# RWKV chunk stage: 25 separate blocks with a hardware loop become one straight program per engine

**Trace summary.** The page is one execution under the profiler, slowest core; times in us unless marked ns, Lnnn a source line. Parts: engine busy times, 40 slices in busy tenths (PEclk is TensorE's granted clock), DMA queues, the critical chain, the costliest instruction groups (busy, mean ns, idle before and its releaser), DMA issues. The chain is left out here.

```text
span 5916.5 us, 91336 instructions
## 1 busy us (share of the span) xinstructions
PE 4642.3 (78%) x32848; PEld 2606.7 (44%) x32848; DVE 3252.4 (55%) x7082; ACT 1582.6 (27%) x4481; POOL 1619.8 (27%) x1404
## 2 busy tenths in 40 slices
PE   8699788887657888787887887588864887878876
PEld 1244788887434333333433332254633433333332
DVE  0333555554437666666666665473334666666664
ACT  0102333332013333332333333212411333323332
POOL 0000000000004444444444445200000544444453
PEclk9799999999779999999999999898777999999999
DMA  8434222223858999999999999732225999999998
GB/s 342 153 106 143 79 67 67 74 77 90 266 199 346 419 410 419 403 418 419 399 419 400 419 399 420 297 113 83 73 108 205 413 419 404 420 403 420 406 420 344
DMA packets 548658, 1697.81 MB, mean 287 GB/s; under 512 B 69282, under 2 KB 345042, under 8 KB 378708
## 3 DMA queue, kind: packets, MB, share of 16 engines
q0 software_dynamic: 184320, 1342.26, 55.0%
q1 hardware_dynamic: 309204, 312.50, 16.2%
q10 hardware_dynamic: 54656, 36.81, 2.0%
HBM read 1587.52 MB, written 103.96 MB: 286 GB/s over the span
## 5 line engine op out<-in xcount | busy, mean ns | idle before, releaser
L2167 PE MATMUL pe_sum<-pe_ring,pe_spread 128*128 128x512 f32 x5120 | 2385.4, 611 | 685.1 <-ACT pe_spread L2227 604.6
L2106 POOL DMA_INDIRECT pe_ring<-in_experts,pe_chosen x1280 | 1564.5, 1222 | 2906.2 <-PE pe_sum L2167 1509.2
L2354 DVE CUSTOM_DVE_ANT_0 pe_junk<-pe_ring,pe_h 128x1024 f32<-128x1024 f32 x1280 | 1567.6, 1225 | 1117.7 <-DMA pe_ring<-in_experts,pe_chosen 1044.1
L2167 PEld LDWEIGHTS pe_sum<-pe_ring,pe_spread 128*128 128x128 f32 x5120 | 937.7, 192 | 2004.4 <-issue 991.9
L2219 ACT ACTIVATE pe_ge<-pe_dots 128x2 f32<-128x2 f32 x640 | 130.2, 203 | 2162.8 <-DVE pe_dots L2354 2162.6
L2227 ACT ACTIVATE pe_spread<-ident,pe_w 128x128 f32<-128x128 f32 x1280 | 443.9, 394 | 59.3 <-ACT pe_w L2222 1.2
L2138 PEld LDWEIGHTS pe_pq<-pe_hT,pe_wq 128*128 128x128 f32 x2560 | 319.7, 198 | 109.6 <-issue 70.8
L2138 PE MATMUL pe_pq<-pe_hT,pe_wq 128*128 128x128 f32 x2560 | 319.2, 281 | 38.0 <-DMA pe_hT<-scratch_h_feat 38.0
L2222 ACT ACTIVATE pe_w<-pe_prob,pe_ge 128x1 f32<-128x1 f32 x1280 | 307.0, 287 | 21.0
L898 POOL COPY rk_value<-rk_raw 128x256 f32<-128x256 f32 x24 | 9.6, 400 | 1042.6 <-POOLq L62 601.7
L635 PE MATMUL pj_ps<-pj_w,pj_xm 128*128 128x512 f32 x512 | 219.9, 592 | 0.0
(11 more groups left out here) (294 smaller groups left out, 5136.0 us busy)
## 6 DMA issues: line engine op xcount, KB each, us to landing
ada_w<-in_ada_w SPq DMA_DIRECT2D x24, 2048.0 KB
rk_raw<-scratch_parts SPq DMA_DIRECT2D x48, 512.0 KB, 4.8
scratch_parts<-pj_o SPq DMA_DIRECT2D x42, 512.0 KB, 3.7
pe_ring<-in_experts,pe_chosen POOLq DMA_INDIRECT x1280, 17.5
pe_wq<-in_peer_wq SPq DMA_DIRECT2D x16, 1024.0 KB, 13.7
scratch_mb<-rk_mbo SPq DMA_DIRECT2D x48, 256.0 KB, 3.1
gc_w<-in_gla_w_in SPq DMA_DIRECT2D x24, 512.0 KB, 4.4
rs_map<-scratch_mb SPq DMA_DIRECT2D x22, 512.0 KB, 9.3
```

The source lines that it names most:

```text
L2106: pool.indirect_dma_start(ring[j % RING][:, :], None, table, bass.IndirectOffsetOnAxis(ap=chosen[:, j:j + 1], axis=0)).then_inc(gathered[j ...
L2167: last = pe.matmul(sums[half][:, :], spread_w[o % DIAGS][:, :], ring[o % RING][:, D + half * 512:D + half * 512 + 512], start=(o == 0), st ...
L2354: dve.tensor_tensor_reduce(junk[:, :], ring[j % RING][:, 0:D], h[:, :], 1.0, 0.0, ALU.mult, ALU.add, dots[:, j:j + 1]).then_inc(dotted, 1)
```

**Old kernel.**

| What | Value |
| --- | --- |
| median of 3 runs | 5920.55 us |
| profiled execution | 5918.71 us, span 5916.5 us |
| TensorE (PE) busy | 4642.3 us, 78% of the span |
| VectorE (DVE) busy | 3252.4 us, 55% |
| ScalarE (ACT) busy | 1582.6 us, 27% |
| window 600 to 1424 us: PE busy, mean granted clock | 725.78 of 824.00 us, 0.96 |
| same window: DVE, ACT busy; share of the DMA engines | 448.98 us, 277.65 us; 0.25 |
| load of `rk_raw` (512 KB), issue to landing, median | 4.8 us |

**Computes.**

```python
def rwkv7_scan(r, w, k, v, kk, b, s0):
    def step(s, inp):
        r_t, w_t, k_t, v_t, kk_t, b_t = inp
        sa = jnp.einsum("bhvk,bhk->bhv", s, kk_t)
        s = s * w_t[:, :, None, :] - sa[..., None] * b_t[:, :, None, :] + v_t[..., None] * k_t[:, :, None, :]
        y = jnp.einsum("bhvk,bhk->bhv", s, r_t)
        return s, y
    xs = tuple(jnp.moveaxis(t.astype(jnp.float32), 1, 0) for t in (r, w, k, v, kk, b))
    s, y = lax.scan(step, s0, xs)
    return jnp.moveaxis(y, 0, 1), s

# rwkv7_mixer, for d in 0, 1 (f flips the time axis for d = 1)
yc, sc = rwkv7_scan(*[f(t) for t in _rwkv7_step_inputs(ctx, d)], s0)
yl, _ = rwkv7_scan(*[f(t) for t in _rwkv7_step_inputs(lat, d)], sc)
```

**Modification.** Each engine runs one program over n = -1 to 23 inside one block; the loop, the barriers between units and the clearing of semaphores between them are gone. Semaphores count on through all units, so every wait has a target that grows with n. The loads have one semaphore for each of the two buffers, and so have the stores. What a barrier had covered is now an explicit wait for each buffer: SyncE loads unit n + 2 once unit n has been summed, its values placed and its bonus made; TensorE turns the tiles of unit n in the bank order 2, 0, 1, 3 and waits ahead of each bank for its last reader of unit n - 1. The load of unit 0 moves from the setup block to the start of the straight program, together with that of unit 1. The arithmetic and the order of operations inside a unit are otherwise kept. In the diff below the bodies whose only edit is the wait target are left out.

```diff
                 for hh in range(2):
                     sp.dma_start(diag[hh * C:hh * C + C, :], t["ident"][0:C, 0:C]).then_inc(loaded, 16)
-                for h in range(H):
-                    sp.dma_start(raws[0][:, :, h, :], parts[:, h].rearrange("j p n -> p j n")).then_inc(loaded, 16)
-                sp.dma_start(vecs_sb[0][:, :, :, :].rearrange("p j h n -> p (j h n)"),
-                             vecs[0:1].rearrange("o j h n -> o (j h n)").broadcast_to([P, 2 * H * P])).then_inc(loaded, 16)
-                sp.wait_ge(loaded, 80)
+                sp.wait_ge(loaded, 32)
...
-        def step(solve, prep, n):
-
-            b, q = solve, prep
-            first = solve is None or (isinstance(n, int) and n == 0)
-            last_two = isinstance(n, int) and n >= n_all - 2
-            own, others = (sems[0], sems[1]) if b == 0 else (sems[1], sems[0])
-            (loaded, bn_ready, kd_ready, summed, exp_done, made, placed, tidied, widened, turned, feat_act, feat_dve, crossed,
-             masked, p_turned, p_moved, started, lv_mm, lv_moved, power_mm, run_mm, power_moved, run_added, solved_mm, solved_act, solved_dve,
-             final_mm, written, stored) = own
-            with nc.Block() as block:
-
-                @block.sync
...
-                    for sem in others:
-                        sp.sem_clear(sem)
-                    if not last_two:
-                        l = 1 - q
-                        for h in range(H):
-                            sp.dma_start(raws[l][:, :, h, :], parts[:, bass.ds((n + 2) * H + h, 1)].rearrange("j o p n -> p (j o) n")
-                                         ).then_inc(loaded, 16)
-                        sp.dma_start(vecs_sb[l][:, :, :, :].rearrange("p j h n -> p (j h n)"),
-                                     vecs[bass.ds(n + 2, 1)].rearrange("o j h n -> o (j h n)").broadcast_to([P, 2 * H * P])
-                                     ).then_inc(loaded, 16)
-                    if b is not None:
-                        sp.dma_start(bonus[bass.ds(n * H, H)].rearrange("h p n -> p h n"),
-                                     bons[b][:, :, :].rearrange("p (h a) n -> p h (a n)", h=H)).then_inc(stored, 16)
...
-                    if n_stored:
-                        sp.wait_ge(stored, 16 * n_stored)
-                    if not last_two:
-                        sp.wait_ge(loaded, 48)
...
-        step(None, 0, -1)
-        step(0, 1, 0)
-        with nc.Fori(0, n_all // 2 - 2) as m:
-            step(1, 0, m * 2 + 1)
-            step(0, 1, m * 2 + 2)
-        step(1, 0, n_all - 3)
-        step(0, 1, n_all - 2)
-        step(1, None, n_all - 1)
-        with nc.Block() as clearing:
-            @clearing.sync
-            def _(sp):
-                for sem in sems[1]:
-                    sp.sem_clear(sem)
...
+        def steps(eng, step):
+
+
+            for n in range(-1, n_all):
+                step(eng, n, n % 2, (n + 1) // 2)
+
...
+            def load(sp, l, at):
+                for h in range(H):
+                    sp.dma_start(raws[l][:, :, h, :], parts[:, bass.ds(at * H + h, 1)].rearrange("j o p n -> p (j o) n")
+                                 ).then_inc(loaded[l], 16)
+                sp.dma_start(vecs_sb[l][:, :, :, :].rearrange("p j h n -> p (j h n)"),
+                             vecs[bass.ds(at, 1)].rearrange("o j h n -> o (j h n)").broadcast_to([P, 2 * H * P])
+                             ).then_inc(loaded[l], 16)
+
+            def store(sp, o, n):
+                sp.wait_ge(written_dve, n * 4 + 4)
+                for hh in range(2):
+                    for d in range(2):
+                        sp.dma_start(rt[bass.ds(n * H, H), hh, d * HD:(d + 1) * HD].rearrange("h p n -> p h n"),
+                                     rtos[o][hh * HD:hh * HD + HD, d * H:(d + 1) * H, :]).then_inc(out_stored[o], 16)
+                sp.wait_ge(written_act, n * 3 + 3)
+                sp.dma_start(y0[bass.ds(n * H, H)].rearrange("h p n -> p h n"), yos[o][:, :, :]).then_inc(out_stored[o], 16)
+                for h in range(H):
+                    sp.dma_start(mb[bass.ds(n * H + h, 1)].rearrange("o d c p n -> p (o d c) n"),
+                                 mbos[o][:, 2 * h:2 * h + 2, :, :, :].rearrange("p d c m n -> p (d c) (m n)")).then_inc(out_stored[o], 16)
+
+            def sync_step(sp, n, b, used):
+                if known(n, lambda n: n < 0):
+                    load(sp, 0, 0)
+                    load(sp, 1, 1)
+                    return
+                sp.wait_ge(tidied, n * 5 + 5)
+                if not known(n, lambda n: n >= n_all - 2):
+                    sp.wait_ge(summed, n + 1)
+                    sp.wait_ge(placed, n * PLACED + 1)
+                    load(sp, b, n + 2)
+                sp.dma_start(bonus[bass.ds(n * H, H)].rearrange("h p n -> p h n"),
+                             bons[b][:, :, :].rearrange("p (h a) n -> p h (a n)", h=H)).then_inc(bon_stored[b], 16)
+                if not known(n, lambda n: n == 0):
+                    store(sp, 1 - b, n - 1)
+
             @block.sync
             def _(sp):
-                sp.wait_ge(stored, 16 * store(sp, stored, 1, n_all - 1))
+                steps(sp, sync_step)
+                store(sp, (n_all - 1) % 2, n_all - 1)
+                for o in range(2):
+                    sp.wait_ge(bon_stored[o], 16 * n_all // 2)
+                    sp.wait_ge(out_stored[o], OUTS * n_all // 2)
+
+            def pool_step(pool, n, b, used):
+                if known(n, lambda n: n == n_all - 1):
+                    return
+                p, q = n + 1, 1 - b
+                pool.wait_ge(loaded[q], used * 48 + 48)
+                if not known(n, lambda n: n <= 0):
+                    pool.wait_ge(final_mm, n * 4)
+                pool.tensor_copy(values[q][:, :, :], raws[q][:, 2, :, :]).then_inc(placed, 1)
+                pool.wait_ge(made, p * 6 + 1)
+                for kk, (d, hh) in enumerate(bank_units):
+                    pool.tensor_copy(zs[q][:, 2 * kk:2 * kk + 2, 0, :], toks[q][:, 5, d, :, hh * HD:(hh + 1) * HD]
+                                     ).then_inc(placed, 1)
+
+            @block.gpsimd
+            def _(pool):
+                steps(pool, pool_step)
+
+            def prepare_vector(dve, p, q, n, used):
...
+                dve.wait_ge(loaded[q], used * 48 + 48)
+                if not known(n, lambda n: n < 0):
+                    dve.wait_ge(made, p * 6)
+                    dve.wait_ge(tidied, p * 5)
+                    dve.wait_ge(widened, p)
+                dve.scalar_tensor_tensor(kds, rate, -1.0, wide(flat(vec[:, 0, :, :])), ALU.add, ALU.mult
...
+                if not known(n, lambda n: n <= 0):
+                    dve.wait_ge(final_mm, n * 4)
+                    dve.wait_ge(placed, n * PLACED)
...
+            def vector_step(dve, n, b, used):
+                side = iter(()) if known(n, lambda n: n == n_all - 1) else prepare_vector(dve, n + 1, 1 - b, n, used)
+                if not known(n, lambda n: n < 0):
+                    if not known(n, lambda n: n == 0):
+                        dve.wait_ge(written_dve, n * 4)
+                    for _ in range(2):
+                        next(side, None)
+                    for kk in (2, 3):
+                        dve.wait_ge(turned, n * 16 + 4 * VECTOR_TURNED[kk])
+                        dve.tensor_copy(feat[:, kk, :, :].rearrange("p a n -> p (a n)"), solve_banks[kk][:, :]
...
+            TURN_ORDER = (2, 0, 1, 3)
+            VECTOR_TURNED = {kk: TURN_ORDER.index(kk) + 1 for kk in range(BK)}
...
+            def scalar_step(sc, n, b, used):
+                side = iter(()) if known(n, lambda n: n == n_all - 1) else prepare_scalar(sc, n + 1, 1 - b, n)
+                if not known(n, lambda n: n < 0):
+                    if not known(n, lambda n: n == 0):
+                        sc.wait_ge(written_dve, n * 4 - 2)
+                    for kk in (0, 1):
+                        sc.wait_ge(turned, n * 16 + 4 * VECTOR_TURNED[kk])
+                        sc.activation(feat[:, kk, :, :].rearrange("p a n -> p (a n)"), solve_banks[kk][:, :], ACT.Copy
...
+            def prepare_tensor(pe, p, q, n, used):
+
+                raw = raws[q]
+                pe.wait_ge(loaded[q], used * 48 + 48)
+                if not known(n, lambda n: n < 0):
+                    pe.wait_ge(exp_done, p * 5)
+                if not known(n, lambda n: n <= 0):
+                    pe.wait_ge(written_dve, n * 4 - 2)
+                    pe.wait_ge(written_act, n * 3)
...
+            def tensor_step(pe, n, b, used):
+                if known(n, lambda n: n < 0):
+                    prepare_tensor(pe, 0, 0, n, used)
+                    return
+                tok, z, V = toks[b], zs[b], values[b]
+                pe.wait_ge(made, n * 6 + 6)
+                for kk in TURN_ORDER:
+                    d, h = pairs[kk]
+                    if not known(n, lambda n: n == 0):
+                        if kk == 2:
```

(175 more changed lines are left out.)

388 lines of the change are left out of this document (132 added, 256 removed).

**After the run.** Change in run time: -0.84%.

The kernel takes 5869.85 us, the median of 4 runs (5865.26 to 5875.49), against 5921.8 us before in the same comparison: a ratio of 0.9916, 95% interval 0.9904 to 0.9928. It is faster by 52 us where 70 us were forecast. The profiled execution spans 5867.1 us against 5916.5 us, 49.4 us less.

The account below looks back on a forecast made before the run. TensorE was taken to set the chunk stage's pace, busy 725.78 of 824.00 us. Savings of 50 + 3 + 18 - 3 + 2 = 70 us gave 5850 us, range 5836 to 5872.

Parts of the forecast that it names:

- nine jumps back, entry and exit of the loop: Chunk stage's loop: each of nine jumps costs TensorE 5 to 6 us, about 50 in all; entry and exit some 3.
- 23 barriers: Boundaries between units: removing what remains there, idleness included, saves 0.8 us for each of 23, 18 us in all.
- start of the stage: Unit 0's load, no longer hidden, delays the first matmul some 6 us; about 3 return, so 3 us are lost.
- end of the stage: End of the chunk stage: the change saves perhaps 2 us there.
- None of the new waits should hold TensorE: Unit boundaries: buffers' last readers end before or during the transposes, loads are issued half a unit or more ahead.
- The way to the other side: Straight-line instructions of 24 units arrive too slowly for TensorE; 6 us of stalls a unit give about 5990 us; slower 0.03.

**Why the prediction was only partly right.**

The forecast was 5850 us, 70 us less than before, and the kernel takes 5869.85 us, 52 us less (ratio 0.9916, 0.9904 to 0.9928). The direction was right, and one term of the sum failed.

| Term | forecast, us | measured, us |
| --- | --- | --- |
| nine jumps back, entry and exit of the loop (removed alone) | 53 | 47.5 |
| 23 barriers (removed after that, with the loads now in mid-unit) | 18 | 3.5 |
| start of the stage | -3 | -4.0 |
| end of the stage | 2 | 2.5 |
| sum | 70 | 49.5, spans differ by 49.4 |

- **Main cause of the gain.** It is the loop's jump back, not the barriers. With the loop alone written out and every barrier kept, the kernel took 5875.3 us (ratio 0.9931, 0.9914 to 0.9948), and the 23 units ran from first to last in 752.7 us instead of 800.2. At each of nine jumps TensorE had stood idle for 4.3 to 4.7 us, and then ran sixteen transposes in 3.4 to 3.7 us instead of 1.9 to 2.0. Around the end of such a stretch its granted clock was at the lower of its two levels, 1.2 GHz (TensorE idle from 785.0 to 789.3 us, clock 0.50 from 787.6 to 794.2, then 1.00 to 859.0); the window across a jump had 0.95 on average, that of a unit without one 1.00. The Trainium skill, "Runtime: NRT & Kernel Launch", section "Instruction fetch mechanics", says that a taken branch to a place outside the two blocks of instructions that the engine holds makes it fetch its target before it can go on; the idle stretches here agree, at 4.3 to 4.7 us.
- **The step that failed: "None of the new waits should hold TensorE", with 18 us for the 23 boundaries.** The term measured 3.5 us. The waits are indeed free: transposes follow the last matmuls of the unit before with no gap. But the prediction took loads that are issued half a unit or more ahead as safe, because it asked only whether they come in time. TensorE's own instructions come by DMA too, in packets of 16384 bytes or 256 instructions, and its new stalls all lie where one packet ends and the next begins, at a packet edge. SyncE now issues 1.3 MB (2 x 512 KB and 256 KB) some 20 us into each unit of 32 us, ahead of TensorE's densest matmuls, and the packets then start 1.8 us later on average than with the loads put back. TensorE ran dry at packet edges for 17.1 us in the stage, against 5.8 us in the written-out program with barriers, and the run of 23 units went from 752.7 only to 749.2 us. These 11.3 us are the larger part of the 14.5 us that are missing from the 18; the other 3.2 us are not listed as waits, and their cause stays open. With the loads put back to the unit's start and no barriers, the stalls were 6.1 us and the run of 23 units 733.8 us, 18.9 us less than with barriers, so the term's size was right for a kernel that leaves the loads where they were. That kernel took 5854.3 us (ratio 0.9896, 0.9879 to 0.9913), 62 us less than before in its own comparison (5916.49 us), where the whole forecast was 70. That a late packet start is how the loads cause the stalls fits the transfer records, but is argued: in the last unit, which has no load, one packet also started 2.0 us later.
- **The way to the other side was the right mechanism, far too large.** The prediction named, as what could turn the gain into a loss, instructions that arrive more slowly than TensorE consumes them, at 6 us a unit, and gave the even pace of the written-out units at the stage's end as evidence against it. It was 17.1 us over 24 units, 0.7 us each. The evidence against it was thin: in the trace of before, three of the four solved units that stand outside the loop have a stall of 0.3 to 0.6 us marked issue (0.63, 0.40 and 0.32 us).
- **What the loads do not explain.** 6.1 us of stalls stayed with the loads put back. With each unit then padded to 1792 instructions (7 packets of 256) and an edge 200 instructions before the unit's end, none was left, and all units after the first took 31.42 to 31.60 us (5851.53 us). With the same padding and an edge 136 before the end, 14 of 24 units stalled there, for 11.0 us, and the time was 5867.43 us. So the place of the edges counts, and a load in flight makes stalls longer and more frequent. Both edges lie among dense matmuls; why the packet starts later at the second stays open.
- **Start and end of the stage.** Unit 0's load, no longer hidden behind the setup, put the first matmul at 609.27 instead of 602.18 us, 7.1 us later where 6 were forecast, and the first solved unit 4.0 us later where 3 were. The end saved 2.5 us where 2 were forecast: from the stage's last instruction to the first of the next stage 9.5 us became 7.0. These sizes held.
- **The jumps, 53 against 47.5 us.** The written-out program has 5.8 us of packet-edge stalls where the loop's body had none in its 20 units. That loop bodies are spared because each jump restarts the packets at a fixed place was only argued; no run tried another place in the loop.

**What to carry to other kernels.**

Read the gaps of a loop at its jump and inside its body apart: here TensorE stood idle for 4.5 us at a jump and 0.7 us at a barrier, and writing out the loop alone brought most of the gain. Before moving a load earlier into a stretch where an engine issues small instructions back to back, ask what it will share the DMA engines with; TensorE's instructions come the same way, and a load that is early enough can be put where TensorE's instruction stream has slack. A wait marked issue in the middle of matmuls that need nothing is worth counting in instructions, with the sequencer's own among them (8 of the 1704 in a unit here, without which the counts drift by 8 from unit to unit): where the counts agree modulo 256, as they did at every stall here, look at the delivery of code.

**What the runs showed of the hardware.**

- TensorE's instructions came in transfers of 16384 bytes, mean 1.14 us each in this stage, and a stalled TensorE went on 1.2 to 1.6 us after the transfer's end. In the stage of the changed kernel two packets never started less than 3.35 us apart, and a packet started 0.6 us (median) after TensorE had crossed the edge before. The densest 256 instructions of a unit took 2.42 us where nothing stalled, and the last 256 took 3.39 us.
- With a load of 1.3 MB issued some 20 us into the unit, such a transfer started up to 3.2 us later than with the load at the unit's start, 1.8 us on average, and it took little longer itself (1.11 us with the DMA engines under 10% busy, 1.26 us with them over 60% busy).
- Twenty-two matmuls added to each unit in time that TensorE waited for VectorE made the kernel no slower: 5851.53 us with them, 5854.3 us without, in two comparisons whose ratios overlap (0.9877 and 0.9896). The 23 units took 7.0 us less (726.8 against 733.8 us); 5.7 us of this are stalls at packet edges that were gone.
